# Layer 1's modulation as GpSimd products and ScalarE sums, and the mixers' buffers cleared by GpSimd

**Trace summary.** One profiled execution on the slowest core, in us unless ns is written; L12 is line 12 of the kernel. 1 busy time (PEld: TensorE's weight loads), 2 busy tenths in 40 slices (PEclk: granted clock), 3 DMA queues, 4 the chain that ended last, 5 costly groups with the idle time before them and its releaser, 6 DMA issues.

```text
span 2477.8 us, 48143 instructions
## 1 busy us (share of the span) xinstructions
PE 2379.9 (96%) x18201; PEld 2144.8 (87%) x18201; DVE 1462.7 (59%) x2429; ACT 1197.9 (48%) x2054; POOL 138.1 (6%) x238
## 2 busy tenths in 40 slices
PE   7999999999999999999999899999999998998998
PEld 5786777777787878999999788999999997898998
DVE  5436546555335556876665764676566657666664
ACT  4536534333325464664444546454454445555553
POOL 1214300000000030000000000000000000000000
PEclk9999999999999999999999999999999998999999
DMA  8640135555333302556555433555546553344654
GB/s 306 216 170 10 42 104 170 162 162 157 110 96 107 103 18 88 182 168 191 162 175 171 136 101 98 155 162 177 172 140 189 171 178 100 105 154 145 191 180 130
DMA packets 101199, 356.44 MB, mean 144 GB/s; under 512 B 11344, under 2 KB 13040, under 8 KB 101072
## 3 DMA queue, kind: packets, MB, share of 16 engines
q1 hardware_dynamic: 86704, 304.45, 39.3%
q0 software_dynamic: 14368, 50.24, 6.4%
HBM read 352.55 MB, written 1.05 MB: 143 GB/s over the span
## 4 chain that ended last, share of the span: by engine, by line
PE 82%; DVE 8%; ACT 4%; issue 3%; DMA 1%; DVEq 1%; ACTq 0%; SPq 0%; POOL 0%
PE ps L732 21%; PE ps L734 21%; PE ps L733 21%; DVE wl L1734 3%; PE ps L749 2%; PE ps L750 2%; PE ps L877 2%; PE ps L753 2%; PE ps L892 2%; PE ps L794 2%; PE ps L863 2%; ACT wh L1276 2%; DMA ada_raw<-in_w_ada 1%; DVE conv L2341 1%; PE ps L800 1%
## 5 line engine op out<-in xcount | busy, mean ns | idle before, releaser
L1734 DVE TENSOR_TENSOR wl<-raw,wh 128x1024 fp32r<-128x1024 f32 x574 | 701.3, 1223 | 506.4 <-ACT wh L1276 503.1
L732 PE MATMUL ps<-hH,wh 128*128 128x272 f32 (+2 forms) x2864 | 890.8, 311 | 8.8 <-DVE silu L2391 3.1
L733 PE MATMUL ps<-hL,wh 128*128 128x272 f32 (+2 forms) x2864 | 872.4, 305 | 0.0
L734 PE MATMUL ps<-hH,wl 128*128 128x272 f32 (+2 forms) x2864 | 871.5, 304 | 0.0
L1276 ACT ACTIVATE wh<-raw 128x1024 fp32r<-128x1024 f32 x574 | 602.4, 1052 | 346.3 <-PE ps L734 321.3
L732 PEld LDWEIGHTS ps<-hH,wh 128*128 128x128 f32 x2864 | 542.3, 189 | 47.2 <-issue 15.6
L734 PEld LDWEIGHTS ps<-hH,wl 128*128 128x128 f32 x2864 | 542.6, 189 | 20.0
L733 PEld LDWEIGHTS ps<-hL,wh 128*128 128x128 f32 x2864 | 543.0, 190 | 18.5 <-issue 0.5
L732 PE MATMUL ps<-actH,wh 128*128 128x272 f32 (+2 forms) x1136 | 344.7, 303 | 3.0 <-DVE wl L1734 2.0
L733 PE MATMUL ps<-actL,wh 128*128 128x272 f32 (+2 forms) x1136 | 344.4, 303 | 0.0
L734 PE MATMUL ps<-actH,wl 128*128 128x272 f32 (+2 forms) x1136 | 344.0, 303 | 0.0
(11 more groups left out here) (300 smaller groups left out, 2890.8 us busy)
## 6 DMA issues: line engine op xcount, KB each, us to landing
raw<-in_w_ffn_gu SPq DMA_DIRECT2D x176, 512.0 KB, 3.5
raw<-in_w_mix SPq DMA_DIRECT2D x98, 512.0 KB, 3.5
raw<-in_w_up SPq DMA_DIRECT2D x88, 512.0 KB, 3.6
raw<-in_w_ffn_down SPq DMA_DIRECT2D x64, 512.0 KB, 3.6
ada_next<-in_w_ada POOLq DMA_DIRECT2D x48, 512.0 KB, 3.9
ada_rest<-in_w_ada POOLq DMA_DIRECT2D x32, 512.0 KB, 4.6
raw<-in_w_out SPq DMA_DIRECT2D x32, 512.0 KB, 3.5
raw<-in_w_down SPq DMA_DIRECT2D x32, 512.0 KB, 3.6
```

What stands on the lines that cost most here:

```text
L732: pe.matmul(out, a_h, b_h, start=start, stop=False)
L733: pe.matmul(out, a_h, b_l, start=False, stop=False)
L734: return pe.matmul(out, a_l, b_h, start=False, stop=stop)
L1734: dve.tensor_tensor(wl[:, slot, :], raw[:, slot, :], wh[:, slot, :].bitcast(F32), ALU.subtract).then_inc(l_split, 1)
```

**Old kernel.**

| stretch or group | what the profile shows |
|---|---|
| whole span | PE busy 2379.9 us (96%), DVE 1462.7 (59%), ACT 1197.9 (48%), POOL 138.1 (6%) |
| chain that ended last, whole span | PE 82%, DVE 8%, ACT 4%, issue 3%, DMA 1% |
| 346 to 600 us (up-projection, layer 0) | PE 249.49 busy, DVE 141.97, ACT 95.72, POOL 18.50 |
| 640 to 760 us (down-projection, layer 0) | PE 120.00 busy (516 matmuls), DVE 40.47, ACT 30.89, POOL 0.00 |
| L1734, VectorE's subtraction of a chunk | 574 of them, 1223 ns each |
| L1276, ScalarE's rounding of a chunk | 574 of them, 1052 ns each |

**Computes.**

```python
for l in range(2):                                        # first block
    mod_x = silu(c) @ w_ada[l] + b_ada[l]                 # 1024 -> 6144
    mod_c = silu(c_ctx) @ w_ada[l] + b_ada[l]
    sh1, sc1, gt1, sh2, sc2, gt2 = split(mod, 6)          # for x and for ctx
    h = rms_norm(x, g_norm1[l]) * (1 + sc1) + sh1
    x = x + gt1 * (three_attentions(h @ w_in[l]) @ w_out[l])
    h = rms_norm(x, g_norm2[l]) * (1 + sc2) + sh2
    u, g = split(dwconv3(h @ w_up[l]), 2)                 # 1024 -> 2 x 2816
    x = x + gt2 * ((silu(g) * u) @ w_down[l])             # ctx likewise
for l in range(2):                                        # second block
    h = h + 0.5 * rms(swiglu(rms(h), w_ffn1_gu[l], w_ffn1_down[l]))
    h = h + rms(token_mixer(rms(h)))                      # FoX attention, gated linear attention, merge
    h = h + 0.5 * rms(swiglu(rms(h), w_ffn2_gu[l], w_ffn2_down[l]))
```

**Patch.** TensorE no longer multiplies layer 1's modulation. The two vectors are spread over the partitions once (8 transposes after the output projection's first chunk); the chunks of w_ada for layer 1 are laid out anew, so that a partition holds two halves of 512 weights of one output feature. GpSimd multiplies a chunk by either vector (two products of 1024 elements), and ScalarE sums each 512 of them with an accumulating copy, four to a chunk. Seven chunks are summed in the output projection, one for each of 18 pairs of the up-projection, 23 in the down-projection. For the last 23, weights and products lie where the up-projection's input was. Two matmuls after the down-projection fold the sums. In the second block GpSimd clears the mixers' buffers as soon as the norm behind the first FFN has been added.

```diff
@@ -48,6 +48,8 @@
 ADA_FIRST = 2 * KT
 EARLY = 3
 RAW_AT = 8
+SUM_OUT, SUM_UP = 7, 18
+SUM_EARLY = SUM_OUT + SUM_UP
 DOWN_PARTS = (8, 8, 6)
 TILES2 = ((0, 16), (16, 128), (144, 128))
 GLA_LEVELS = 7
@@ -98,7 +100,7 @@
         return self.i * (self.unroll // d) + (base + self.k) // d
 
 
-def steps(eng, n, unroll, peel=0):
+def steps(eng, n, unroll, peel=0, tail=0):
 
     turns = n // unroll
     if turns - peel < 2:
@@ -107,7 +109,10 @@
         for k in range(unroll):
             yield Step(i, k, unroll)
     if turns > peel:
-        with eng.Fori(peel, turns) as i:
+        with eng.Fori(peel, turns - tail) as i:
+            for k in range(unroll):
+                yield Step(i, k, unroll)
+        for i in range(turns - tail, turns):
             for k in range(unroll):
                 yield Step(i, k, unroll)
     for k in range(n - turns * unroll):
...
@@ -211,6 +217,16 @@
         nsq = sb("nsq", [P, 2, T1])
         nrstd = sb("nrstd", [P, 2, T1])
         assert top[0] <= first_top
+
+        top[0] = arena
+        c_turn = sb("c_turn", [P, 2, 4, P])
+        top[0] = arena + 4 * T1 * SUM_UP
+        weights_a = sb("weights_a", [P, 2, CH])
+        top[0] = arena + 4 * T1 * (FT + SUM_UP)
+        products_a = sb("products_a", [P, 2, 2, 512])
+        assert top[0] == ffn_top
+        weights_b = nc.alloc_sbuf_tensor_at("weights_b", [P, 2, CH], F32, offset=base + h_at)
+        products_b = nc.alloc_sbuf_tensor_at("products_b", [P, 2, 2, 512], F32, offset=base + h_at + 8 * CH)
 
         top[0] = arena
         rows_in = sb("rows_in", [P, n_rows // P, P])
@@ -246,9 +262,9 @@
         assert top[0] <= pair_top and pair_top <= slab_bytes, (top[0], pair_top)
         shared_top = first_top
         top[0] = shared_top
-        ada_next = sb("ada_next", [P, CH])
-        ada_next_rows = sb("ada_next_rows", [P, 4 * P])
-        silu_pad = sb("silu_pad", [P, KT, 32])
+        c_wide = sb("c_wide", [P, 2, 512])
+        c_sums = sb("c_sums", [P, 2, 2 * NADA])
+        fold = sb("fold", [P, 64])
         assert top[0] <= slab_bytes, top[0]
 
         top[0] = arena
...
@@ -709,9 +731,30 @@
                                                   ALU.mult)
                     last.then_inc(pair_scaled, 1)
                 if l == 0:
+                    pool.wait_ge(pair_pv, PAIR_STEPS[0])
+                    for j in range(2):
+                        pool.dma_start(weights_a[:, j, :], io["w_ada"][1, j]).then_inc(weights_loaded[j], 16)
+                    pool.wait_ge(c_wide_ready, 2)
                     for j in range(NADA):
-                        pool.wait_ge(ada_used, NADA + j)
-                        pool.dma_start(ada_next[:], io["w_ada"][1, j]).then_inc(ada_next_loaded, 16)
+                        weights, products = (weights_a, products_a) if j < SUM_EARLY else (weights_b, products_b)
+                        pool.wait_ge(weights_loaded[j % 2], 16 * (j // 2 + 1))
+                        for v in range(2):
+                            if j:
+                                pool.wait_ge(c_summed, 2 * (j - 1) + v + 1)
+                            pool.tensor_tensor(products[:, v], weights[:, j % 2, :].rearrange("p (g k) -> p g k", g=2),
+                                               c_wide[:, v].unsqueeze(1).to_broadcast([P, 2, 512]),
+                                               ALU.mult).then_inc(c_product, 1)
+                        loads = range(j + 2, j + 3)
+                        if j + 2 in (SUM_EARLY, SUM_EARLY + 1) or j + 2 >= NADA:
+                            loads = ()
+                        if j + 1 == SUM_EARLY:
+                            up, loads = stages["up0"], range(j + 1, j + 3)
+                            pool.wait_ge(chunk_used, RING + up.n0 + up.n)
+                        if loads:
+                            pool.wait_ge(c_product, 2 * j + 2)
+                        for i in loads:
+                            pool.dma_start(weights[:, i % 2, :] if i < SUM_EARLY else weights_b[:, i % 2, :],
+                                           io["w_ada"][1, i]).then_inc(weights_loaded[i % 2], 16)
 
             pool.wait_ge(h_ready, 24)
             pool.dma_start(xT[:, :, X2:X0], io["metaT"].rearrange("(k p) t -> p k t", p=P)).then_inc(meta_loaded, 16)
@@ -721,6 +764,14 @@
                 for dst, name in ((mask[:, T2 - P:T2], "causal"), (lmask[:], "lmask"), (wal[32:48], "wal%d" % l)):
                     src = io["w_alpha"][l].rearrange("r (t c) -> r t c", c=P) if name.startswith("wal") else io[name]
                     pool.dma_start(dst, src).then_inc(mix_tables, 16)
+                pool.wait_ge(x_tile, 8 * post_before[norms["post_ffn1", l].idx] + 8)
+                pool.memset(xlev[:, 0], 1.0).then_inc(pool_set, 1)
+                pool.memset(xlev[:, 1], 1.0).then_inc(pool_set, 1)
+                pool.memset(cum_hl[:].bitcast(F32), 0.0).then_inc(pool_set, 1)
+                pool.memset(nsel[:].bitcast(F32), 0.0).then_inc(pool_set, 1)
+                pool.memset(att[:], 0.0).then_inc(pool_set, 1)
+                pool.memset(att0[0:NMETA], 0.0).then_inc(pool_set, 1)
+                pool.memset(mask[:, 0:T2 - P], 0.0).then_inc(pool_set, 1)
 
 
 
@@ -801,28 +852,23 @@
                                      start=True, stop=True)
                 last.then_inc(ada_turned, 1)
 
-            def next_ada_first(s):
-
-                if s.j >= 4 + GROUP:
+            def widen(s):
+
+                if s.j:
                     return
-                if s.j == 0:
-                    pe.wait_ge(silu_c_ready, 2)
-                if s.j == 4:
-                    pe.wait_ge(ada_row_ready, ADA_GROUPS + 1)
-                pe.wait_ge(ada_next_loaded, 16 * (s.j + 1))
-                ada_chunk(4, s.k, ada_next, silu_pad)
-                if s.j == 4:
-                    turn_rows(7, 0, ada_next_rows)
-
-            def next_ada(s):
-
-                g = s.i + 1
-                if s.k == 0:
-                    pe.wait_ge(ada_row_ready, ADA_GROUPS + g)
-                pe.wait_ge(ada_next_loaded, 16 * (s.j + 4) + 16)
-                ada_chunk(4, s.k, ada_next, silu_pad)
-                if s.k == 0:
-                    turn_rows(7, g - 1, ada_next_rows)
+                pe.wait_ge(c_turn_ready, 1)
+                for v in range(2):
+                    for j in range(4):
+                        last = pe.transpose(ps[:, 4 + 2 * v, j * P:(j + 1) * P], c_turn[:, v, j, :], ident[:])
+                    last.then_inc(c_turned, 1)
+
+            def fold_sums():
+
+                pe.wait_ge(fold_ready, 1)
+                pe.wait_ge(c_summed, 2 * NADA)
+                for g in range(2):
+                    last = pe.matmul(ps[64 * g:64 * g + 64, 7, 0:2 * NADA], fold[:], c_sums[:, g, :], start=True, stop=True)
+                last.then_inc(ada_turned, 1)
 
             def down(st, T, src, p0, lo=0):
                 for s in steps(pe, st.n, 12):
@@ -1036,15 +1082,14 @@
                 next(attention, None)
                 pe.wait_ge(pair_l, 6 * (l + 1))
                 pe.wait_ge(diff_l, 2 * (l + 1))
-                feature_major(S[f"out{l}"], tq, peel=1 - l, after=None if l else next_ada_first)
+                feature_major(S[f"out{l}"], tq, peel=1 - l, after=None if l else widen)
                 n = norms["n2", l]
                 norm(n)
                 first_group(S[f"up{l}"], hh_ready, h_ready, 8 * split_before[n.idx], T=tq)
-                feature_major(S[f"up{l}"], tq, after=None if l else next_ada, skip=GROUP)
+                feature_major(S[f"up{l}"], tq, skip=GROUP)
                 down(S[f"down{l}"], tq, (actH, actL), pair0[f"up{l}"])
                 if l == 0:
-                    pe.wait_ge(ada_row_ready, 2 * ADA_GROUPS)
-                    turn_rows(7, ADA_GROUPS - 1, ada_next_rows)
+                    fold_sums()
 
 
             def mix(l):
@@ -1090,7 +1135,7 @@
                     else:
                         pe.wait_ge(vt_copied, 8 * (l + 1))
                         pe.wait_ge(cum_ready, l + 1)
-                        pe.wait_ge(mix_set, 2 * (l + 1))
+                        pe.wait_ge(mix_set, l + 1)
                     pe.wait_ge(mix_evicted, MIX_DENSE * l + FIRST_FQK + 2 * u.p + 2)
                     for c in range(2):
                         r = slice(64 * c, 64 * c + 64)
@@ -1496,7 +1541,7 @@
                         split(st, Step(0, ci, RING))
                     if ci == Z_AT + 4:
 
-                        act.wait_ge(mix_set, 2 * l + 1)
+                        act.wait_ge(pool_set, 7 * (l + 1))
                         for r in (0, 32, 64, 96):
                             last = act.activation(nsel[r:r + 8], ident[r:r + 8, r:r + 8].unsqueeze(2).to_broadcast([8, 8, P]),
                                                   ACT.Copy, scale=-1.0)
@@ -1605,15 +1650,28 @@
                         head_high(t)
                 values_to_sbuf(S[f"v{l}"], v_tok, 4, after_values)
                 pair_attention(l)
```

(69 more changed lines are left out.)

**Outcome.** The kernel needs nearly the same time, 0.27% less.

The kernel after takes 2470.12 us (median of 17 runs, 2466.52 to 2475.97) against 2477.88 us before (17 runs, 2474.06 to 2481.84): a ratio of 0.9973, 95% interval 0.9966 to 0.998. That is 7.8 us off where 34 were forecast. The profiled execution took 2474.26 us.

What follows compares the result with a forecast made beforehand. TensorE was taken to bound the first block's output, up- and down-projections. From 2477.65 us, less 44 (modulation) and 5 (clears), plus 2 (transposes, folding) and 13 (waiting), came about 2444 us, range 2424 to 2470.

Steps and rivals of the forecast that it cites:

- GpSimd's products: Layer 1's modulation chunks: 1.9 us a product, about 5 us a chunk, against 5.0 us asked for by the down-projection.
- What TensorE is spared: First block's three projections: 48 chunks at 0.70 us (34) and eleven groups of turning matmuls (about 10), some 44 us off.
- The transposes and folding matmuls: TensorE's added work to widen the vector and fold the sums: about 2 us put back.
- The clears: Mixers' clears of att and nsel, 0.91 and 0.92 us, with small neighbours 2.5 us a layer: 5 us off.
- Mutual blocking: GpSimd's products and VectorE's splits delay each other: 7.4 us a chunk, 63 us in the down-projection, kernel near 2494; chance 0.07.
- the 13 us charged for waiting: ScalarE waiting for GpSimd's products ahead of the splits: 8 us in the down-projection, 5 in the output projection.

**Why the prediction was wrong.**

**The main cause.** The new modulation nets nothing, because what TensorE saves in the up-projection is lost again in the down-projection, where GpSimd's products cannot keep up: a chunk of the modulation took 6.7 us there, while the stage asks for one with each of its 24 chunks of weights, every 5.1 us (123 us for 24). Of the 39 us, about 18 are the products' own length, and about 21 that GpSimd's products and VectorE's subtractions hold each other up. TensorE's stages moved by -43.4 us (up-projection, 285.6 to 242.2), +39.1 (down-projection with its norm, 130.4 to 169.5) and +3.1 (output projection, 57.5 to 60.6). With the late products cut to a sixteenth of their width, and every load, wait and sum left in, the down-projection took 130.3 us again and the kernel 2427.95. The 7.8 us that were gained are in the main the clears of the second block's mixers, which moved to GpSimd: with the clears alone put back on VectorE the kernel took 2476.27 us, 0.9995 of the kernel before (0.9983 to 1.0006).

**What TensorE is spared: right, a little low.** Forecast were 44 us, from 0.70 us for each of 48 chunks and 0.98 us for a group of turning matmuls. 41 chunks and ten groups lay in the up-projection, 38.5 us by these prices, and it gave 43.4. The price of a chunk took the up-projection's matmuls at the down-projection's 0.2326 us; the kernel after does 1056 of them in 242.20 us, 0.229 each, which makes a chunk 0.78 and the sum 41.6. The transposes and folding matmuls, charged at 2 us, took 1.0 and 0.6.

**The clears: right in size.** Forecast were 5 us, from two clears of 0.91 and 0.92 us on the chain and their neighbours in each mixer. Putting them back cost 6.2 us in the median (2476.27 against 2470.12). In the chain of that kernel the last clear is followed by four operations of ScalarE, 1.06 us each, on the same buffer; with the clears on GpSimd neither is in the chain. One part was not in the forecast: in the traces before and after, the stretch from the mixer's norm to its cross products is 5.55 and 4.43 us shorter, but 2.4 and 1.0 of that are the cross products' matmuls themselves (6.79 us in both mixers before, 4.42 and 5.77 after). They ran at a granted clock of 0.50 before, when TensorE had stood still for 3.8 and 3.5 us in two waits ahead of them, and of 0.85 and 0.61 after, when those waits were 1.8 and 1.7 us.

**GpSimd's products: mis-sized.** The prediction took 1.9 us for a product, from twice the slope of one-input operations, and about 5 us a chunk, which it took to be what the down-projection asks for; it charged 8 us of waiting there and 5 in the output projection. An undisturbed product took 2.41 us (median); two, with a load issue of 0.59 and a gap of 0.30, make 5.7 us. With VectorE's operations kept out of its way GpSimd went at exactly that, 5.69 us a chunk, and the stage took 148.0 us: 17.6 above before, 9.6 more than charged. The Trainium skill, "GPSIMD Engine Reference", section "3.1 Elementwise — side-by-side cycle accounting", has 4497 ns for a two-input add of 2048 elements; half of it, an estimated 2.25 us for 1024, is near the 2.41 us measured here. With the load issue and the gap a chunk would come to about 5.4 us by it.

**Mutual blocking: named and set aside.** The prediction held it as its way to a slower kernel: each of a chunk's two products waits for a subtraction, 7.4 us a chunk, 63 us in the down-projection, with a chance of 0.07. In its sum it charged nothing for it. It does occur, at a lower price: 6.7 us a chunk, and 21.5 us of the stage. It goes both ways. VectorE's subtraction of a chunk, 1225 ns in that stage before, took 2975 in the mean and up to 4.42 us; 23 of 24 ended 1.1 us after the end of a product, ten of them after outlasting two. Where one got in between two products, the second product took up to 3.40 us instead of 2.41. With VectorE's second operand taken from PSUM instead of SBUF, in the same place and with as many elements, its operation took 1220 ns, the products 2.41 us, the down-projection 148.0 us instead of 169.5 and the kernel 2437.54. The Trainium skill, "SBUF — State Buffer", section "Who interferes with whom", says that a VectorE instruction with two SBUF inputs contends with a GpSimd instruction that reads SBUF, and that one with at most one SBUF input, outside the two-port modes, does not; these runs agree with both halves (2975 and 1220 ns).

**How blocking reached the end.** GpSimd's own chain got longer in two ways of about equal size: eleven products that lasted 1.0 us more, and four waits for ScalarE's sums, 12.8 us in all against 1.8 with the operand from PSUM. ScalarE was late because it had waited for VectorE's update of xT, which stood behind a blocked subtraction. TensorE waits for the late subtraction itself (17.0 us in ten waits in the down-projection), ScalarE waits for products (35.6 us) ahead of its next rounding, and the last sums come 9.7 us after TensorE has done the down-projection, since the folding matmuls of the modulation need all 48 chunks. The output projection went the same way: the prediction charged 5 us there against about 6 saved, and it became 3.1 us longer; with the operand from PSUM it took 54.6 us, 2.9 less than before.

**The sum.** -43.4 + 39.1 + 3.1 for the three stages and about -6 for the clears are about -7, near the 7.8 us measured. The term that failed is the 13 us charged for waiting: the down-projection took 39.1 us more, and the output projection 3.1 on top of the 5.9 that its seven chunks and one group should have freed, together 48. The three stages do not account for all of the kernel's movement in each run: with short products the kernel fell by 42.2 us where they account for 39.8, with the operand from PSUM by 32.6 where they account for 28.0. The rest lies outside these stages and was not traced to a cause; single executions of one kernel spread over 5 to 10 us.

**What to carry to other kernels.**

Work moved to an idle engine needs its rate set against the rate at which its consumer asks for it, in the stage with the shortest period: here 5.7 us a chunk against 5.1 in the down-projection, though in the up-projection one chunk for each pair of weight chunks (11 us) ran unnoticed. Before two-input SBUF operations are put on GpSimd, look at what VectorE does in the same stretch: here a subtraction with two SBUF inputs waited for the products (2975 ns and not 1225) and a product for it (up to 3.40 us and not 2.41), and an operation with one operand in PSUM did neither. An idle share of 94% (GpSimd before) says nothing of either.

**What was not expected of the hardware.**

A waiting VectorE instruction can be passed over. The subtraction of 656.76 us began inside the first of two products (655.31 to 657.69), and did not get in when that ended: the second product ran from 657.69 to 660.08, and the subtraction ended 1.1 us after that. The Trainium skill, "SBUF — State Buffer", section "Who interferes with whom", says of VectorE's two-port modes that whoever issues first gets the shared port pair for the whole instruction and the other blocks. Here the operation is a subtraction with two SBUF inputs; in ten cases a product that began after it went ahead of it, and in eleven it got in before the second product. Of both kinds there are some that began 1.4 us after the start of their pair; what decides between them the runs do not show. The timeline's row of the second product:

```profile
657.69 2.39 POOL L744 TENSOR_TENSOR products_b<-weights_b,c_wide 128x1024 f32<-128x1024 f32 x1
```

VectorE's instruction that waits for GpSimd counts as busy in the records: 4.41 us are recorded, of which only the last 1.1 come after the products' end. A rise in the mean time of an untouched group (1223 to 1349 ns over all 574) was the first sign of the blocking.

TensorE's clock fell where these waits stopped it. In the kernel after, TensorE stood for 2.67 us before 668.35 us (VectorE's subtraction released it), and the seven matmuls from there on started 0.43 us apart (the first two 0.57) instead of 0.23. The first of them in the timeline:

```profile
668.35 0.77 PE L783 MATMUL ps<-actH,wh 128*128 128x512 f32 x1 [2.67 <-DVE wl L1796]
```

The stretches around it (busy us, granted clock third from the right):

```profile
640.00:665.00 25.00, 23.36 (x97) 18.19 (x96) 12.57 (x8) 13.64 (x35) 20.05 (x12) 0.98 0.49 163
668.30:671.40 3.10, 3.05 (x7) 2.49 (x8) 0.00 (x0) 1.12 (x5) 2.78 (x3) 0.50 0.61 168
672.00:675.00 3.00, 3.00 (x14) 2.41 (x14) 2.31 (x1) 1.96 (x5) 3.00 (x2) 1.00 0.50 167
```

The granted clock is 0.50, the lower of the two levels (1.2 GHz), after the wait and 1.00 again (2.4 GHz) some 3 us later. Over the down-projection it is 0.92 against 1.00 before and with short products, and TensorE is busy 136.57 us against 126.20 before for the same work. As GpSimd sets the pace there, what the clock itself costs was not measured apart.
